# Split projection steps gathered into every second place of the recurrence schedule

**Trace summary.** The page is one execution under the profiler, slowest core; times in us unless marked ns, Lnnn a source line. Parts: engine busy times, 40 slices in busy tenths (PEclk is TensorE's granted clock), DMA queues, the critical chain, the costliest instruction groups (busy, mean ns, idle before and its releaser), DMA issues. The chain is left out here.

```text
span 1299.0 us, 41394 instructions; the slowest of 8 cores (1277.5 to 1299.0 us)
## 1 busy us (share of the span) xinstructions
PE 1179.0 (91%) x18370; PEld 942.7 (73%) x18370; DVE 621.6 (48%) x1752; ACT 556.2 (43%) x1160; POOL 245.7 (19%) x202
## 2 busy tenths in 40 slices
PE   5599979799989999999998998998999999799997
PEld 3499866676667676666666766766767788699997
DVE  0600116146674665665676666567466564111003
ACT  4321124356555553554555555455555343231103
POOL 0621200143221222223123122222122110000000
PEclk9699979899997987997997988799798699799999
DMA  6061220301001001001000100100000700799950
GB/s 216 1 199 37 84 72 33 122 2 52 3 3 52 4 3 53 4 3 42 15 3 5 52 3 5 51 4 3 20 4 3 263 4 5 238 340 345 345 204 18
DMA packets 15657, 94.55 MB, mean 73 GB/s; under 512 B 3164, under 2 KB 7016, under 8 KB 8568
## 3 DMA queue, kind: packets, MB, share of 16 engines
q1 hardware_dynamic: 15480, 91.91, 20.6%
HBM read 90.00 MB, written 1.90 MB: 71 GB/s over the span
## 5 line engine op out<-in xcount | busy, mean ns | idle before, releaser
L954 ACT ACTIVATE rwkv_SP<-rwkv_SU,rwkv_PC 64x64 f32<-64x64 f32 x272 | 93.3, 343 | 115.3 <-DVE rwkv_SU L1118 98.9
L1102 DVE COPY rwkv_SU<-psum 64x64 f32<-64x64 f32 x272 | 59.9, 220 | 95.9 <-PE psum L1342 90.1
L1118 DVE SCALAR_TENSOR_TENSOR rwkv_SU<-psum,rwkv_PC,rwkv_SP 64x64 f32<-64x64 f32 x240 | 67.9, 283 | 61.8 <-PE psum L1346 56.2
L107 PE MATMUL psum<-h_high,rwkv_w_high_k 128*128 128x448 f32 (+1 forms) x192 | 86.3, 450 | 7.2 <-POOL rwkv_w_low_k L755 6.6
L107 PE MATMUL psum<-h_high,rwkv_w_high_v 128*128 128x448 f32 (+1 forms) x192 | 87.2, 454 | 0.0
L1342 PEld LDWEIGHTS psum<-rwkv_rhs,rwkv_XT 64*64 64x64 f32 x544 | 27.5, 137 | 59.0 <-DVE rwkv_rhs L1098 42.1
L108 PE MATMUL psum<-h_low,rwkv_w_high_v 128*128 128x448 f32 (+1 forms) x192 | 69.5, 362 | 0.0
L108 PE MATMUL psum<-h_low,rwkv_w_high_k 128*128 128x448 f32 (+1 forms) x192 | 69.5, 362 | 0.0
L109 PE MATMUL psum<-h_high,rwkv_w_low_v 128*128 128x448 f32 (+1 forms) x192 | 69.2, 361 | 0.0
L109 PE MATMUL psum<-h_high,rwkv_w_low_k 128*128 128x448 f32 (+1 forms) x192 | 69.0, 360 | 0.0
L768 POOL TENSOR_TENSOR rwkv_pp<-rwkv_cs,rwkv_sg 128x384 f32<-128x384 f32 x16 | 16.2, 1010 | 278.7 <-DVE rwkv_cs L1003 278.7
(11 more groups left out here) (294 smaller groups left out, 2804.5 us busy)
## 6 DMA issues: line engine op xcount, KB each, us to landing
end_ring<-in_w_ff SPq DMA_DIRECT2D x14, 2048.0 KB, 36.6
panel_raw<-in_panels SPq DMA_DIRECT2D x10, 1024.0 KB, 6.8
x<-in_w_kv SPq DMA_DIRECT2D x8, 1024.0 KB, 4.9
gate_tiles<-in_w_gates SPq DMA_DIRECT2D x4, 2048.0 KB, 18.4
x<-in_xT SPq DMA_DIRECT2D x4, 1028.0 KB, 14.6
x<-in_w_r SPq DMA_DIRECT2D x8, 512.0 KB, 5.8
end_ring<-in_w_out SPq DMA_DIRECT2D x2, 2048.0 KB, 25.7
x<-in_w_ff SPq DMA_DIRECT2D x2, 2048.0 KB, 39.1
```

The source lines that it names most:

```text
L107: nc.tensor.matmul(out, w_hi, x_hi, start=k == 0, stop=False)
L954: act_c.done((f"sp{h}", c, u), nc.scalar.activation(SP[half[h], :], SU[u % 2][half[h], c, 0, h, :], ACT.Copy, scale=PC[half[h], b, c:c + 1]))
L1102: vec_c.done((f"u{h}", c, u), nc.vector.tensor_copy(SU[u % 2][half[h], c, 1, h, :], UU[half[h], :]))
L1118: vec_c.done((f"s{h}", c, u), nc.vector.scalar_tensor_tensor(dst, SS[half[h], :], PC[half[h], b, c:c + 1], SP[half[h], :], ALU.mult, ALU.add))
```

**Starting point.**

| | before |
|---|---|
| time, median of 3 runs | 1322.94 us (1305.98 to 1323.17) |
| span of the profiled execution, slowest core | 1299.0 us (cores 1277.5 to 1299.0) |
| PE busy | 1179.0 us (91%) |
| DVE busy | 621.6 us (48%) |
| ACT busy | 556.2 us (43%) |
| POOL busy | 245.7 us (19%) |

**Reference program.**

```python
h = rmsnorm(x, norm_mix)
z = h @ w_in                      # r, k, v columns among others
zs = z + (prev - z) * shift_mu
# per head, per token
sa = jnp.einsum('nhvk,nhk->nhv', s, a_t)
s = s * w_t[:, :, None, :] + sa[..., None] * b_t[:, :, None, :] + v_t[..., None] * k_t[:, :, None, :]
y = jnp.einsum('nhvk,nhk->nhv', s, r_t)
```

**Modification.** A fill place with an even number now issues two steps (three in the last unit of a pair), one with an odd number issues none. Before, every place issued one, and in the last unit of a pair the even ones two. The number of steps per unit stays 16 (24).

```diff
@@ def fill(w, i) @@
                     if w >= UNITS:
                         gate_products(w, i)
                         return
-                    for _ in range(1 + (tail(w) and i % 2 == 0)):
+                    for _ in range((2 + tail(w)) * (i % 2 == 0)):
                         next(running["steps"])
                     if i == FILLS - 1:
                         assert next(running["steps"], None) is None
```

**After the run.** The edit cost 1.3% of the run time.

| | before | after |
|---|---|---|
| time, median (4 runs each) | 1315.78 us (1305.98 to 1323.17) | 1329.09 us (1327.53 to 1330.21) |
| ratio to before | | 1.0126, 95% interval 1.0089 to 1.0164 |
| span of the profiled execution | 1299.0 us | 1328.4 us (time 1330.21 us) |

A forecast was written before the change was run, and what follows sets the result against it. TensorE was taken as the recurrence's bound, busy 634 of 680 us. Gaps less saved switches added 19 us and clock dips perhaps 5 to 10 us, less some lead-in saving, for a forecast of 1341 us, range 1308 to 1372.

The forecast's parts named there:

- the saving: TensorE in the recurrence: eight visits fewer in each of 24 units, 0.21 us each, 40 us less work.
- the gaps: TensorE idle in the recurrence where emptied fills no longer cover VectorE's evacuation: about 2.6 us per unit.
- the one wait for the state: After the s products in the recurrence the next link can start no earlier than about 1.05 us.
- three units of lead-in: Units without hops, ahead of the others: some saving expected there, given no size of its own.
- the two places behind y3 and y4: Doubled places in the recurrence, now straight behind emptied ones: each waits 0.3 us for the masked product.
- y3: Emptied place in the recurrence: its own product of 0.5 us leaves 0.2 to 0.3 us open.
- the sum of 19 us: Recurrence, 21 units: 2.6 us of new gaps less 1.7 us saved in each, 19 us more.
- Waits that VectorE's queue makes: Existing chain waits, such as 0.75 and 1.28 us, grow when the covering step moves ahead of the link.
- more low stretches: Clock dips behind waits, one step taking 1.29 us instead of 0.81: a few more add perhaps 5 to 10 us.

**Why the prediction was right, and which of its terms were not.**

A hop is one link of the serial chain: small products on TensorE (rhs, u or s) that VectorE must evacuate before the next link. A place is what stands between two hops, named after its main work; its fill is the projection step put there. A merge is a step moved from an odd place behind the step of the even place before it; the change makes eight in a unit.

The prediction was a somewhat slower kernel, 18 us over the time then known, 1322.94 us: TensorE saves switches between projection steps and other products, but the emptied fills leave it idle while VectorE evacuates a link of the serial chain, and the idle time outweighs the saving. Measured were 13.3 us on one chip and 17.6 us on another (ratios 1.0126, interval 1.0089 to 1.0164, and 1.0135, interval 1.0103 to 1.0168). The forecast of 1341 us lies 12 us above the measured 1329.09 us; 7 us of that are the time it started from, which came down to 1315.78 us with one more execution.

**The main cause is idle time of TensorE on the recurrence's chain.** From the first to the last hop, mean of eight cores, TensorE's busy time fell by 22.9 us (744.5 to 721.6) and its idle time rose by 41.8 us (50.0 to 91.8); the stage grew by the difference, 18.9 us. In the waits of the slowest core, that of the rhs products for the updated state grew from 6.9 to 28.0 us and that of the s products for the copied u from 17.6 to 30.4 us.

**The emptied places open the gaps.** With merges only at the two odd fills whose places hold nothing else for TensorE (the bare ones, centre and gate), the kernel took 1.0150 of the time before, and 14.6 of its 16.4 us of new idle time were the one wait for the state. This wait had been forecast: after the s products the next link can't start for about 1.05 us, and the trace after has 1.03 us with nothing in between.

**Other places, the same merges.** With the doubled steps in the odd fills and the even ones empty, again eight merges per unit, the kernel took 0.998 of the time before; this had been expected, 6 us faster to 2 us slower, but it came out so partly by luck. The gaps were as expected, 31.5 us more idle time or 1.5 us a unit. Busy time fell by 33.9 us, but this run had 31.7 us less at 1.2 GHz, which had not been foreseen and is worth some 10 us by the estimate under **The clock**; the merges themselves then saved some 24 us, as in the change, and without the clock the stage would have come out some 8 us longer than before. So the choice of places is worth 10.5 us of idle time against the change on the same chip, and the rest of the difference came through the clock.

**The saving was sized too high.** Forecast were 0.21 us for each of eight merges in 24 units, 40 us. Where other products cover the hop, a pair of places does give 0.2 us (0.80 us less at the turned keys, 0.60 us more at w1, the doubled place ahead of them). But over 21 units of the stage busy time fell by only 22.9 us, 22.9 / (21 x 8) = 0.14 us a merge. The three units of lead-in, which the 40 us counted too, brought nothing visible: the first evacuation began at 297.8 us before and 299.4 us after, mean of the cores. Argued, not shown: where a wait opens, the end of the products before it is part of the gap already, so the switch saved there is worth less. (With merges at the two bare places alone busy time fell by only 1.2 us, 0.03 us a merge.)

**The gaps were sized too high as well.** 2.6 us per unit were forecast, 2.0 measured (41.8 / 21). They also lie elsewhere than forecast: the two places behind y3 and y4 were to wait 0.3 us each for a masked product, and in the middle unit of a pair their idle time rose by 0.00 and 0.12 us; y3, put at 0.2 to 0.3 us, rose by 0.4 us in that unit and by 0.65 and 0.9 us in the first and last; y0, named by no term, rose by 0.1 to 0.2 us. In the 21 units that have hops the saving was forecast 12 us too high (35.3 against 22.9 us) and the gaps 13 us too high (54.6 against 41.8 us). The two errors cancel, and that the sum of 19 us met the stage's 18.9 us is luck, no proof of its terms.

**Waits that VectorE's queue makes.** The forecast said that they grow when a covering step moves ahead of them. The one at y3, once a unit, is the copy of u behind the token shift of k, which itself waits for ScalarE: 1.28 us in the unit read before, 1.54 us in the one read after. With merges only at the two places whose other products cover the hop (grams and turned keys), places that gained locally, this wait still rose from 17.6 to 25.7 us: time saved on TensorE ahead of such a link is handed over to it.

**The clock.** The forecast allowed 5 to 10 us for more low stretches. Over the 21 units their number did grow, from 11.6 to 14.1 a core, but stretches at 1.2 GHz made up 145.2 us of the stage before and 150.0 us after. From core to core before, 31.5 us more of them went with 10.0 us more stage (core 4: 128.9 and 789.8 us, core 2: 160.4 and 799.8 us), about 0.3 us for each (0.2 to 0.4 in the other seven traces), so 4.8 us are worth about 1.5 us, a rough estimate: too much was allowed here, and the change is not slower through its clock. The Trainium skill ("TensorE: Matmul & The Clock Gate", section "What's actually happening") has the gate follow how busy the array has lately been. The trace agrees as far as it goes: before the change 47 of the 103 stretches of the eight cores begin in the small r products of a pair's last unit, and nearly all others shortly behind a wait. In other arrangements the clock weighs more: the one with the odd fills doubled had 113.5 us low, and its stage was 21.3 us shorter than the change's, 10.3 us by less idle time and 11.0 us by less busy time, and 36.5 us less at the lower clock are worth 11 us by the same estimate. Why that order of work keeps the clock up for longer, no run here shows.

**What two runs contradicted.** Merges at those two covered places alone were expected to gain 10 to 14 us and lost 9.4 us (ratio 1.0083); the mean stage was only 3.7 us longer, and the slowest cores had up to 179 us at the lower clock. By the estimate above its 11.2 us more at 1.2 GHz make up that 3.7 us; without them the busy time saved, some 6 us, and the idle time gained, 5.9 us, would have cancelled. Taking the bare merges out of the change was expected to give back 12 to 18 us and gave 3.5 us, although the idle time fell by 15.0 us as expected: 8.9 us came back as busy time. So the cost of a single merge in the company of others stays open: alone, the two covered merges cost 9.4 us, the two bare ones 16.7 us and the four whose places keep one short product 10.5 us, all together 17.6 us. Part of it is clock: the bare merges alone came with 5.0 us more at 1.2 GHz, and on top of the six others with 8.8 us less, by the estimate a swing of some 4 us. The rest no run here separates.

**What to carry to other kernels.**

On an engine that is 93% busy and also carries a serial chain, independent work is worth most between the links: count for each place what is left there (here 0.27 us of hop plus what stands beside it) against the round trip through the other engine (0.7 to 1.05 us), before moving work for the sake of fewer switches. If steps are to be gathered, gather them in the places that would else be bare and empty the covered ones; but expect little: here even that gained only 0.2%, with help from the clock, and emptying two covered places alone lost 0.8%. A link that waits for another engine's queue swallows what is saved ahead of it, and with a maximum over eight cores the clock of the slowest can decide a difference of half a per cent.

**What the runs showed of the hardware that was not expected.**

A matmul in the reduced fp32 format follows another in 0.20 us at 448 columns, but the first one behind fp32 products takes 0.31 us to the next, and fp32 products follow the last one after 0.29 us, all at a granted clock of 1.00; so a lone step of three takes 0.81 us and a second step behind it 0.60 us. And the same matmuls in another order moved the time at 1.2 GHz in the stage from 146.3 to 113.5 us (mean of the cores), with TensorE idle for 92.0 and 81.5 us; the kernel before had 145.2 us of it with only 50.0 us idle. So how much of a stage runs at the lower level depends on the order of its work and not only on the sum of its idle time. In the closing products of one profiled execution the granted clock was 0.81 for 44 to 75 us a core, a level that none of the other seven traces has; there the stretch behind the last hop took 206.3 us instead of 195.9 us.
